# The block inversion of a recurrent mixer with two matrix products a level in place of three

## The diff under test

The product for X goes. After each sum VectorE transposes Y in blocks of 32x32 into X. The mask moves from the product Q to M: GpSimd prepares one masked copy of M for each of levels 1 to 4 (level 5 uses M itself), and ScalarE copies the product M Y unmasked from PSUM into a packed Q, used by one level after another. Mask constants change to match, the clearing of Q goes, and two semaphores are merged into others. In level 5 VectorE adds only the rows that the unmasked M leaves right, in two instructions a group.

```diff
-            for ap, odd in ((r_X, 1), (r_Y, 0)):
-                pool.tensor_copy(ap..., cc("ident64")...).then_inc(sem("Q_zero"), 1)
-            for lv in range(1, 5):
-                pool.memset(r_Q[lv].rearrange("p t h s -> p (t h s)"), 0.0).then_inc(sem("Q_zero"), 1)
+            pool.tensor_copy(r_Y..., cc("ident64")...).then_inc(sem("level_masked"), 1)
+            def of_level(lv):
+                for t in range(TT):
+                    if lv == 1:
+                        pool.wait_ge(sem("mat_done"), 2 * t + 1)
+                    pool.tensor_tensor(r_level[lv][:, t, :, :], r_M[:, t, :, :],
+                                       cc("level_lower", CH * (lv - 1), CH).unsqueeze(1).to_broadcast([P, HEADS, CH]), ALU.mult
+                                       ).then_inc(sem("level_masked"), 1)
+            of_level(1)
+            of_level(2)
+            of_level(3)
+            of_level(4)
...
+                def level_products(lv):        # ScalarE
+                    for i in range(4):
+                        act.wait_ge(sem("invQ_mm"), 4 * (lv - 1) + i + 1)
+                        act.activation(r_Q[:, i].rearrange("p h s -> p (h s)"), ps[:, i % 2, 0:8 * CH // 2], ACT.Copy
+                                       ).then_inc(sem("invQ"), 1)
...
+                def transposed_blocks(i):      # VectorE
+                    t, g = i // 2, i % 2
+                    dve.transpose(r_X[:, t, g::2, :], r_Y[:, t, g::2, :]).then_inc(sem("invX"), 1)
...
                     if name == "M":
-                        do(dve.tensor_tensor(by_parity(r_M, t), src, all_heads(cc("strict_lower")), ALU.mult))
-                        settle()
-                        half = src[:, :, :, 0:CH:2]
-                        do(dve.tensor_tensor(half, half, all_heads(cc("first_lower"))[:, :, :, 0:CH:2], ALU.mult))
-                        settle()
-                        ins = dve.tensor_tensor(by_parity(r_X, t)[:, :, :, 0:CH:2], half,
-                                                all_heads(cc("ident64"))[:, :, :, 0:CH:2], ALU.add)
+                        dve.tensor_tensor(by_parity(r_M, t), src, all_heads(cc("strict_lower")), ALU.mult
+                                          ).then_inc(sem("mat_done"), 1)
...
+                        dve.wait_ge(sem("mat_done"), step + 1)
+                        transposed_blocks(2 * t)
+                        transposed_blocks(2 * t + 1)
...
-                    def q_part(i):
-                        t, g = i // 2, i % 2
-                        dve.wait_ge(sem("invQ_mm"), 4 * (lv - 1) + i + 1)
-                        dve.tensor_tensor(blocks(r_Q[lv][:, t, g::2, :], lv, 1), packed(g, lv),
-                                          blocks(wide(cc("level_upper", CH * lv, CH)), lv, 1), ALU.mult
-                                          ).then_inc(sem("invQ"), 1)
...
-                        y = blocks(r_Y[:, t, g::2, :], lv, 1)
-                        ins = dve.tensor_tensor(y, packed(2 + g, lv), y, ALU.add)
+                        for rows in ((slice(0, P),) if lv < 5 else (slice(0, CH // 2), slice(CH, 3 * CH // 2))):
+                            y = blocks(r_Y[rows, t, g::2, :], lv, 1)
+                            ins = dve.tensor_tensor(y, packed(2 + g, lv)[rows], y, ALU.add)
+                        ins.then_inc(sem("invY"), 1)
                         if lv < 5:
-                            x = blocks(r_X[:, t, g::2, :], lv, 0)
-                            ins = dve.tensor_tensor(x, packed(4 + g, lv), x, ALU.add)
-                        ins.then_inc(sem("invY"), 1)
+                            dve.wait_ge(sem("invY"), 4 * (lv - 1) + i + 1)
+                            transposed_blocks(i)
...
                         for h, rows, at in unit_blocks(i):      # TensorE
-                            ins = pe.matmul(ps[rows, i % 2, at], r_M[rows, i // 2, h, :],
+                            ins = pe.matmul(ps[rows, i % 2, at], r_level[lv][rows, i // 2, h, :],
                                             blocks(r_Y[rows, i // 2, h, :], lv, 1), start=True, stop=True)
...
                         pe.wait_ge(sem("invQ"), 4 * (lv - 1) + i + 1)
+                        pe.wait_ge(sem("invX"), 4 * (lv - 1) + i + 1)
...
-                        for h, rows, at in unit_blocks(i):
+                        for n, (h, rows, at) in enumerate(unit_blocks(i)):
                             ins = pe.matmul(ps[rows, 2 + i % 2, at], r_X[rows, i // 2, h, :],
-                                            blocks(r_Q[lv][rows, i // 2, h, :], lv, 1), start=True, stop=True)
-                        if lv < 5:
-                            for h, rows, at in unit_blocks(i):
-                                ins = pe.matmul(ps[rows, 4 + i % 2, at], r_Q[lv][rows, i // 2, h, :],
-                                                blocks(r_X[rows, i // 2, h, :], lv, 0), start=True, stop=True)
+                                            r_Q[rows, i, n // 2, :], start=True, stop=True)
                         ins.then_inc(sem("invY_mm"), 1)
```

More of the change, by code:

```diff
@@ L77 @@
 CONSTS = [("ident", 128), ("ones", 128), ("strict_lower", 64), ("strict_upper", 64),
-          ("incl_upper", 64), ("first_lower", 64), ("level_upper", 6 * 64), ("ident64", 64),
+          ("incl_upper", 64), ("unused", 64), ("pair_upper", 64), ("level_lower", 5 * 64), ("ident64", 64),
           ("not_chunk_start", 256), ("head2", 2), ("head16", 30), ("descending", 8)]
@@ L100, in shape_constants @@
     put("ident64", (t == s) * 1.0)
-    put("first_lower", ((t // 2 == s // 2) & (t > s)) * 1.0)
+    put("pair_upper", ((t // 2 == s // 2) & (t < s)) * 1.0)
     levels = []
-    for n in range(6):
+    for n in range(1, 6):
         m = 2 ** n
-        levels.append(((t // (2 * m) == s // (2 * m)) & (t // m % 2 == 0) & (s // m % 2 == 1)) * 1.0)
-    put("level_upper", np.concatenate(levels, 1))
+        levels.append(((t // (2 * m) == s // (2 * m)) & (t // m % 2 == 1) & (s // m % 2 == 0)) * 1.0)
+    put("level_lower", np.concatenate(levels, 1))
     put("not_chunk_start", np.broadcast_to((np.arange(SEQ) % CH != 0) * 1.0, (P, SEQ)))
@@ L361, in build @@
                  for i in range(6)]
-        r_Q, r_X = [None, *spare[:5]], spare[5]
+        r_level, r_X = [None, *spare[:4], r_M], spare[5]
+        r_Q = spare[4].rearrange("p t h s -> p (t h s)")[:, 0:1024].rearrange("p (i h s) -> p i h s", i=4, h=8)
         def ring_slot(i):
@@ L604, in _ @@
             pool.wait_ge(used, FIRST["rwkv_o"])
-            for ap, odd in ((r_X, 1), (r_Y, 0)):
-                pool.tensor_copy(ap.rearrange("p t h (s two) -> p (t h) s two", two=2)[:, :, :, odd],
-                                 cc("ident64").rearrange("p (s two) -> p s two", two=2)[:, :, odd].unsqueeze(1
-                                 ).to_broadcast([P, TT * HEADS, CH // 2])).then_inc(sem("Q_zero"), 1)
-            for lv in range(1, 5):
-                pool.memset(r_Q[lv].rearrange("p t h s -> p (t h s)"), 0.0).then_inc(sem("Q_zero"), 1)
+            pool.tensor_copy(r_Y.rearrange("p t h (s two) -> p (t h) s two", two=2)[:, :, :, 0],
+                             cc("ident64").rearrange("p (s two) -> p s two", two=2)[:, :, 0].unsqueeze(1
+                             ).to_broadcast([P, TT * HEADS, CH // 2])).then_inc(sem("level_masked"), 1)
+            def of_level(lv):
[9 more added lines that the diff above has]
+            of_level(4)
             for name in ("Arb", "Aak", "Ark"):
@@ L850, in rwkv @@
                                          bias=one_less[:, 24 + j:25 + j])
-                ins.then_inc(sem("a_new"), 1)
+                ins.then_inc(sem("decay"), 1)
                 act.wait_ge(sem("decay"), 2)
@@ L884, in rwkv @@
                                    ).then_inc(sem("turned"), 1)
+                level_products(1)
                 for q in range(4):
@@ L887, in rwkv @@
                                    ACT.Copy).then_inc(sem("turned"), 1)
+                level_products(2)
                 for q in range(4):
@@ L890, in rwkv @@
                                    ACT.Copy).then_inc(sem("turned"), 1)
+                level_products(3)
                 for q in range(4):
@@ L898, in rwkv @@
                     ins.then_inc(sem("turned"), 1)
+                level_products(4)
                 for q in range(4):
@@ L901, in rwkv @@
                                    ACT.Copy).then_inc(sem("turned"), 1)
+                level_products(5)
                 for b in range(8):
@@ L1354, in rwkv @@
                 do(dve.tensor_tensor(slot(10), slot(10), slot(1), ALU.mult))
-                dve.wait_ge(sem("a_new"), 1)
+                dve.wait_ge(sem("decay"), 3)
                 do(dve.tensor_tensor(slot(9), slot(7), slot(9), ALU.mult))
                 settle()
-                dve.wait_ge(sem("decay"), 3)
+                dve.wait_ge(sem("decay"), 4)
                 dve.wait_ge(sem("rwkv_copied"), 8)
@@ L1371, in rwkv @@
```

(54 more changed lines are left out.)

## The computation

```python
kk = heads(k * k_k).astype(f32)
kk = kk / jnp.maximum(jnp.sqrt(jnp.sum(kk * kk, axis=-1, keepdims=True)), 1e-12)
k = k * (1.0 + (a - 1.0) * k_a)
...
y = _wkv7_scan(r_h, heads(decay), k_h, v_h, kk, kk * heads(a).astype(f32))
```

## Baseline

| what | value |
|---|---|
| time, median of 3 runs | 1143.2 us (1138.07 to 1148.17) |
| span of the profiled execution | 1140.8 us |
| PE busy | 1058.8 us, 93% of the span |
| DVE busy | 466.7 us, 41% |
| ACT busy | 466.6 us, 41% |
| POOL busy | 364.5 us, 32% |
| chain that ended last | PE 80%, DMA 11%, DVE 4%, ACT 2%, issue 2% |

### One profiled run, no edit

How to read it: one execution, slowest core, us unless ns; L and a number is a source line. 1 busy time by engine, 2 the same in 40 slices (tenths; PEclk the granted TensorE clock), 3 DMA queues, 4 the chain that set the end, 5 groups by cost and what they waited for, 6 DMA issues and landing times.

```text
span 1140.8 us, 21901 instructions
## 1 busy us (share of the span) xinstructions
PE 1058.8 (93%) x9661; PEld 889.5 (78%) x9674; DVE 466.7 (41%) x722; ACT 466.6 (41%) x673; POOL 364.5 (32%) x87
## 2 busy tenths in 40 slices
PE   6999999999999999899999999999999989867765
PEld 5899889989988988799978999898888755533331
DVE  2042421100117566442276867876633452111102
ACT  5445355553557744312346343542753321200111
POOL 4878756888782332500300000000565000000000
PEclk9999999999999989999999999999999889988888
DMA  9755565556553351000236997977546969999994
GB/s 364 252 175 184 177 196 164 162 188 204 191 183 118 108 185 56 4 3 4 76 129 255 372 354 268 330 274 244 184 148 243 404 244 422 421 421 421 421 419 183
DMA packets 104835, 261.01 MB, mean 229 GB/s; under 512 B 6433, under 2 KB 61089, under 8 KB 91441
## 3 DMA queue, kind: packets, MB, share of 16 engines
q1 hardware_dynamic: 99424, 249.78, 60.0%
q10 hardware_dynamic: 5328, 10.03, 2.7%
HBM read 258.74 MB, written 1.05 MB: 228 GB/s over the span
## 4 chain that ended last, share of the span: by engine, by line
PE 80%; DMA 11%; DVE 4%; ACT 2%; issue 2%; SPq 1%; POOL 0%; DVEq 0%; ACTq 0%; POOLq 0%
PE ps L1943 19%; PE ps L1945 18%; PE ps L1944 18%; DMA ring<-in_w_expert_down 4%; DMA arena<-in_w_expert_down 2%; DMA ring<-in_w_expert_gate 2%; DMA arena<-in_w_expert_gate 2%; PE ps L2691 2%; PE ps L2760 2%; PE ps L2319 2%; PE ps L2328 2%; PE ps L2664 1%; PE ps L2332 1%; PE ps L2025 1%; PE ps L2678 1%
## 5 line engine op out<-in xcount | busy, mean ns | idle before, releaser
L592 POOL TENSOR_TENSOR wlo<-raw,whi 128x2048 fp32r<-128x2048 f32 x74 | 341.6, 4630 | 486.5 <-DVE diag L1108 246.7
L1943 PE MATMUL ps<-Hh,whi 128*128 128x256 f32 x832 | 238.4, 287 | 1.6 <-DVE Hl L1602 1.6
L1944 PE MATMUL ps<-Hl,whi 128*128 128x256 f32 x832 | 236.3, 284 | 0.0
L1945 PE MATMUL ps<-Hh,wlo 128*128 128x256 f32 x832 | 236.3, 284 | 0.0
L640 ACT ACTIVATE whi<-raw 128x2048 fp32r<-128x2048 f32 x116 | 219.3, 1909 | 27.3 <-PE ps L1945 20.7
L1943 PEld LDWEIGHTS ps<-Hh,whi 128*128 128x128 f32 x832 | 160.7, 193 | 1.9 <-issue 1.4
L1944 PEld LDWEIGHTS ps<-Hl,whi 128*128 128x128 f32 x832 | 160.6, 193 | 0.9 <-issue 0.2
L1945 PEld LDWEIGHTS ps<-Hh,wlo 128*128 128x128 f32 x832 | 160.5, 193 | 0.0
L1943 PE MATMUL ps<-whi,Fh 128*128 128x512 f32 x256 | 100.2, 391 | 0.0
L1944 PE MATMUL ps<-wlo,Fh 128*128 128x512 f32 x256 | 99.8, 390 | 0.0
L1945 PE MATMUL ps<-whi,Fl 128*128 128x512 f32 x256 | 99.7, 389 | 0.0
(11 more groups left out here) (393 smaller groups left out, 1785.6 us busy)
## 6 DMA issues: line engine op xcount, KB each, us to landing
raw<-in_ffn_w SPq DMA_DIRECT2D x64, 1024.0 KB, 5.3
arena<-in_w_ada SPq DMA_DIRECT2D x24, 1024.0 KB, 7.3
ring<-in_w_expert_gate SPq DMA_DIRECT2D x24, 1024.0 KB, 26.2
ring<-in_w_expert_up SPq DMA_DIRECT2D x24, 1024.0 KB, 26.0
raw<-in_sgu_w_in SPq DMA_DIRECT2D x16, 1024.0 KB, 6.3
arena<-in_w_expert_down SPq DMA_DIRECT2D x14, 1024.0 KB, 25.4
ring<-in_w_expert_down SPq DMA_DIRECT2D x14, 1024.0 KB, 26.6
raw<-in_rwkv_w_rkv SPq DMA_DIRECT2D x12, 1024.0 KB, 5.1
```

What stands on the lines that cost most here:

```text
L592: pool.tensor_tensor(wlo[n % RING][:, :], raw[n % RING][:, :], whi[n % RING][:, :].bitcast(F32), ALU.subtract).then_inc(lo_done, 1)
L1943: pe.matmul(o, sh, mh, start=start, stop=False, skip_group_check=True)
L1944: pe.matmul(o, sh, ml, start=False, stop=False, skip_group_check=True)
L1945: return pe.matmul(o, sl, mh, start=False, stop=stop, skip_group_check=True)
```

## Expected

The prediction took TensorE as the bound where the change acts, the chain of waits running through it without a gap. It summed 1143.2 - 14.9 + about 0.5 for new waits = 1128.8 us, predicting 1129 us, range 1123 to 1141.

## Measured

Faster: a run takes 1.2% less time than it did.

The changed kernel takes 1125.14 us, the median of four runs (1123.28 to 1130.43). The kernel before, with one more run beside it, has a median of 1140.63 us. The ratio is 0.9878, 95% interval 0.9839 to 0.9917, so the change saves 13.9 us (1140.63 x 0.0122), and between 9.5 and 18.4. This ratio is an estimate of its own; the quotient of the two medians is 0.9864, a difference of 15.5 us, inside the same interval.

The account below looks back on a forecast made before the run.

Parts of the forecast that it names:

- The main term: Recurrent mixer's inversion, levels 1 to 4: deleting L2332's sixteen TensorE passes of 0.93 us takes 14.9 us off the chain.
- VectorE kept up: Inversion levels: with a transpose of about 0.68 us, VectorE needs 1.8 us a group against two TensorE passes, 1.87 us.
- the 0.54 us that the forecast set beside it: Inversion levels: L871's 128x512 time; ScalarE's 128x256 copy was to cost less and fit under a 0.93 us pass.
- The term for new waits: Added to the forecast sum: about 0.5 us for new waits.
- the look at GpSimd: Eight new masks, 2.25 us each from about 457 us; three older ones end near 492, well before level 4's end.
- the sum of 14.4 us: Whole kernel: the forecast's net saving, 14.9 us of deleted passes less about 0.5 us for new waits.
- the start of the sum: Whole kernel: the time before the change, 1143.2 us, from which the forecast subtracted its saving.
- The case for the other side: Inversion levels: transpose takes 2.7 us, VectorE 15.2 us a level against 13.7, kernel about 1146 us; slower by over 1%: 0.07.

## Review

### Why the prediction was right

The forecast was 1129 us (1123 to 1141) and faster by over 1%; the kernel took 1125.14 us, ratio 0.9878.

**The main term held.** The forecast took the whole saving from the deleted third product: sixteen TensorE passes of 0.93 us, 14.9 us, all of it on the chain. This is the main cause of the outcome. With that product and its sum on VectorE taken out of the old kernel, and neither transposes nor new masks, the five levels went from 67.98 to 53.05 us, 14.93 less, and the kernel took 1126.09 us. With sixteen such passes put back into the changed kernel, and everything else left as changed, it took 1139.93 us, ratio 0.9982 to the old one: the gain was gone.

**VectorE kept up.** The transpose of 128x512 was estimated at 0.68 us from another instruction of that size and measured 0.707. A group needs 0.42 + 0.71 + 0.65 = 1.78 us where TensorE gives it 1.87. The copy on ScalarE took 0.384 us and fitted under a pass; the 0.54 us that the forecast set beside it is the pace of eight overlapping copies, and one of those lasts 0.625. In levels 1, 3 and 4 the saving was 3.73 or 3.74 us, the full four passes. The Trainium skill ("VectorE: DVE Perf Modes", section "The three transpose paths") says that VectorE's transpose works in 32x32 blocks only, with 311 ns for 128x128 bf16; no run here has that shape.

**The term for new waits was too small and had no cause.** The forecast allowed about 0.5 us. Level 2 lost 1.02 us of its 3.73 to one wait. The step that failed is the look at GpSimd: the three older masks were checked only against the time when their results are needed, the end of level 4, and ended at 489.2 us, well before that. (The forecast said near 492; its own terms give 457 + 8 x 2.25 + 13.54 = 488.5.) What was not asked is what else runs beside them. The eight new masks (16.27 us for seven) push the three older ones from 465.5-479.1 to 475.3-489.2 us, into the level where VectorE multiplies values by the bonus. Two of those products took 2.74 and 3.92 us instead of 0.65, and each ended 0.55 us after a GpSimd mask did. With the three masks started later, the products took 0.65 us each, level 2 took 10.01 us, and the subtractions that now ran beside the masks took up to 3.95. The Trainium skill ("SBUF — State Buffer", section "Who interferes with whom") says that a VectorE instruction with two SBUF inputs contends with a GpSimd instruction that reads SBUF, that the lock on the ports they share is exclusive, and that the order of issue decides who waits. The traces agree: VectorE's instruction, begun while a mask ran, stood until that mask had ended.

**A saving was missed.** The forecast left out of the sum the VectorE work on M that the change drops ahead of the levels. It was on the chain where TensorE ran at full clock: two operations, 0.72 and 0.69 us, stood between M and the first mask on the transposed matrices. The old kernel with only the third product taken out needed 20.24 us from the bonus products to level 1, the changed one 19.32: 0.92 us. The two errors cancel, 14.93 - 1.02 + 0.92 = 14.83 us, inside the measured 9.5 to 18.4: that the sum of 14.4 us came out so near is in part luck. Of the 3.7 us between 1128.8 and the measured 1125.14, 2.6 come from the start of the sum, 1143.2 us, which one more run put at 1140.63.

**The other 2.3 us between the two profiled spans are not the change's.** The spans differ by 17.5 us. The profiled execution of the old kernel had TensorE at a granted clock of 0.50 for some microseconds around 453 us, and its bonus products took 4.54 us instead of 3.47. The old kernel without the third product ran them in 3.47 us, and in the two runs of the changed kernel with doubled transposes TensorE was at half clock there for a time as well (bonus products of 4.40 us in one of them). What brings it on, no run shows.

**The case for the other side was reckoned too mildly.** The forecast put a transpose four times as slow at 1146 us by adding up VectorE's time and setting it against a level's length; no run tried that rate. Reckoned so, a transpose done twice costs nothing: 0.42 + 1.41 + 0.65 = 2.5 us a group, four groups 9.9 us, in a level of 10.0. Measured, that kernel took 1139.64 us and its levels 69.65 instead of 54.07: two VectorE instructions, a 128x32 scaling and one of the products by the bonus, stood 4.13 and 3.23 us behind GpSimd's masks, TensorE waited 5.5 us for VectorE, and was then granted half its clock from 490 to 514 us. With the masks started later as well, levels 1 and 2 took 10.00 us each, as the sum has it, and all five 56.46. So a group of VectorE's may take longer than two passes as long as four of them fit in a level; what a sum of busy times leaves out is the wait behind GpSimd, and the clock after it.

### What to carry to other kernels

Where one engine runs without a gap on the chain, a deleted pass of it is worth its whole duration (sixteen of 0.93 us gave 14.93 here). A replacement on other engines is free as long as it fits in the stretch that it hides behind and nothing holds it up: price it against the length of that stretch, here a level, not by its share of the span. When work is added ahead on GpSimd, ask not only whether its results come in time but what it pushes later, and beside which VectorE instructions that then runs, those with two SBUF inputs first, but a small scaling with one was held up as well: that was 1.0 us here, and 13.2 us once VectorE had 0.7 us more a group. A chain that leaves the busy engine for some microseconds can cost more than the wait: behind waits of 1.7 and 3.9 us TensorE's clock was granted at half here, and a pass took 1.71 us.

### What the runs showed of the hardware

- A VectorE tensor_tensor with both inputs in SBUF (128x512, 0.65 us alone) stood until the running GpSimd instruction ended: 2.74 and 3.92 us in the changed kernel, 3.92 and 3.95 with the masks moved. A 128x32 tensor_scalar, with one SBUF input, took 1.71 and 4.13 us instead of 0.18. In the changed kernel the tensor_tensors ended 0.55 us and the tensor_scalar 0.10 us after the GpSimd instruction.
- In the same stretches transposes (0.71 us), reductions (0.64 us) and tensor_tensors with one input in PSUM (0.42 us) kept their own time. GpSimd's third mask, due while VectorE's instruction stood waiting, took 4.98 us where the other two took 4.53 and 4.55.
- The block transpose of 128x512 float32 took 0.707 us, 9% above a tensor_tensor of that size with two SBUF inputs (0.650).
- With doubled transposes, after waits of 1.7 and 3.9 us, TensorE's granted clock was 0.50 for over 20 us, although it was busy throughout from 492 us on; the level 3 passes took 1.71 us each in that time. With the masks moved as well, after one wait of 1.6 us, it was 0.65 from 504 to 508 us and 1.00 from 508 on; after the 0.6 us wait of the changed kernel it stayed at 1.00.
- The clock also fell without a wait. In the kernel before it was 0.58 from 450 to 456 us with TensorE busy all 6.00 us, and with doubled transposes 0.55 from 450 to 452; in four of the seven traces it stayed at 1.00 from 448 to 470 us. No run shows what makes the difference.
